# Sums of squares of a head by token quarter in four 32-column groups, the norm factor on 128x130 and spread by four DMAs

### Which function is being tuned?

```python
def finish(x, attn_o, ret_o, gr, w_out, norm2_g, w_up, w_down, final_norm_g):
    ...
    rn = ret_o * lax.rsqrt(jnp.mean(jnp.square(ret_o), -1, keepdims=True) + EPS)
    rg = rn.reshape(b, n, RET_HEADS * RET_DV) * jax.nn.silu(gr.astype(jnp.float32))
    mixed = jnp.concatenate([attn_o.astype(x.dtype), rg.astype(x.dtype)], -1) @ w_out
    ...
```

### Which lines change?

Each head's squares are summed in four matmuls of 130 tokens instead of two of 512 and 8. Each uses 32 columns of ones and writes its own 32 partitions of one bank, so that variance, root and Newton step run once on 128x130, in which every group of 32 partitions holds one token quarter. Four DMAs from SyncE then copy one row of each group to all 128 partitions and a quarter of the 520 columns, and VectorE multiplies as before. A bank filling less is used for each head. SyncE's loop over the heads is split into the first head and seven others, so that the spread of one head's factor stands among the loads of the next, ahead of the wait for the head's end; the last one stands in the loads of the output weights.

```diff
-FILLS_A, FILLS, TAKES = 14, 22, 23
+FILLS_A, FILLS, TAKES = 14, 21, 22
+TQ = 520 // QUARTERS
+SPREADS = 48 + 16 * QUARTERS
...
+            def spread_norm(i):
+
+                sp.wait_ge(s_hs, 2 * i + 2)
+                for j in range(QUARTERS):
+                    sp.dma_start(rq[:, TQ * j:TQ * j + TQ],
+                                 rk[GROUP * j:GROUP * j + 1, 0:TQ].unsqueeze(1).to_broadcast([1, P, TQ])
+                                 ).then_inc(s_spread, 16)
+
+            def head_loads(i, first=False):
                 for u in range(8):
                     off = (OFF_VR, OFF_QR, OFF_KR, OFF_GR)[u // 2]
                     load_unit(u % 2, unit_of(TILE_HEAD) + 8 * i + u, rows(w_in, u % 2, off + P * i))
                     if u == 4:
+                        if not first:
+                            spread_norm(i - 1)
                         sp.wait_ge(s_head, i + 1)
...
             def out_units(i):
                 for u in range(4):
                     load_unit(u % 2, unit_of(TILE_OUT) + 4 * i + u, rows(w_out, u % 2, 256 * i + P * (u // 2)))
+                    if (i, u) == (1, 0):
+                        spread_norm(NH - 1)
...
             def squares(i):
 
-                for n, cols in enumerate((slice(0, NP_), slice(NP_, T))):
-                    pe.wait_ge(s_sq, 2 * i + 1 + n)
-                    pe.wait_ge(s_xd, TAKES * i + bank_free(20 + n))
-                    mm(B[:, head_bank(20 + n), 0:cols.stop - cols.start], ones[:, :], rv[:, cols]).then_inc(s_xp, 1)
+                pe.wait_ge(s_sq, 2 * i + 2)
+                pe.wait_ge(s_xd, TAKES * i + bank_free(20))
+                for j in range(QUARTERS):
+                    last = mm(B[GROUP * j:GROUP * j + GROUP, head_bank(20), 0:TQ], ones[:, 0:GROUP], rv[:, TQ * j:TQ * j + TQ])
+                last.then_inc(s_xp, 1)
...
-                act.wait_ge(s_xd, TAKES * i + taken(21))
-                act_fn(rk[:, :], rv[:, :], ACT.Sqrt).then_inc(s_hs, 1)
+                act.wait_ge(s_xd, TAKES * i + taken(20))
+                act_fn(rk[:, 0:TQ], rv[:, 0:TQ], ACT.Sqrt).then_inc(s_hs, 1)
...
-                dve.wait_ge(s_spread, 48 * i + 48)
+                dve.wait_ge(s_spread, SPREADS * i + 48)
...
-                for n, cols in enumerate((slice(0, NP_), slice(NP_, T))):
-                    v.tensor_scalar(rv[:, cols], B[:, full(20 + n), 0:cols.stop - cols.start], 1.0 / P, EPS,
-                                    ALU.mult, ALU.add).then_inc(s_xd, 1)
+                v.tensor_scalar(rv[:, 0:TQ], B[:, full(20), 0:TQ], 1.0 / P, EPS, ALU.mult, ALU.add).then_inc(s_xd, 1)
...
-                dve.wait_ge(s_hs, i + 1)
-                newton(rk[:, :], rv[:, :], rq[:, :])
-                step(v.tensor_tensor(rk[:, :], rk[:, :], ro[:, :], ALU.mult))
+                dve.wait_ge(s_hs, 2 * i + 1)
+                newton(rk[:, 0:TQ], rv[:, 0:TQ], rv[:, TQ:2 * TQ], done=s_hs)
+                dve.wait_ge(s_spread, SPREADS * (i + 1))
+                step(v.tensor_tensor(rk[:, :], rq[:, :], ro[:, :], ALU.mult))
                 v.scalar_tensor_tensor(out=row(mix, i + NH), in0=rk[:, :], scalar=0.5, in1=rg[:, :],
                                        op0=ALU.mult, op1=ALU.mult).then_inc(s_head, 1)
```

More of the change, by code:

```diff
@@ L443, in build @@
                 "sample_state_stored", "sample_spread", "ret_squared", "gate_tanh",
-                "ret_sqrt", "head_done"))
+                "ret_root_and_inverse", "head_done"))
         (s_t1h, s_t1p, s_t1, s_xb, s_n2, s_n2m, s_n2v, s_n2s, s_nf, s_nfm, s_nfv, s_nfs, s_yt,
@@ L545, in _ @@
             load_unit(1, unit_of(TILE_VA) + 1, rows(w_in, 1, OFF_VA))
-            with sp.Fori(0, NH) as i:
+            def spread_norm(i):
[5 more added lines that the diff above has]
+            def head_loads(i, first=False):
                 for u in range(8):
@@ L557, in _ @@
                                      ).then_inc(s_rs, 16)
+            head_loads(0, first=True)
+            with sp.Fori(1, NH) as i:
+                head_loads(i)
             for n, (t, half) in enumerate(((0, 0), (1, 0), (0, 1), (1, 1))):
@@ L2148, in dve_head @@
                                             op0=ALU.add, op1=ALU.mult))
-                dve.wait_ge(s_hs, i + 1)
-                newton(rk[:, :], rv[:, :], rq[:, :])
-                step(v.tensor_tensor(rk[:, :], rk[:, :], ro[:, :], ALU.mult))
+                dve.wait_ge(s_hs, 2 * i + 1)
+                newton(rk[:, 0:TQ], rv[:, 0:TQ], rv[:, TQ:2 * TQ], done=s_hs)
+                dve.wait_ge(s_spread, SPREADS * (i + 1))
+                step(v.tensor_tensor(rk[:, :], rq[:, :], ro[:, :], ALU.mult))
                 v.scalar_tensor_tensor(out=row(mix, i + NH), in0=rk[:, :], scalar=0.5, in1=rg[:, :],
                                        op0=ALU.mult, op1=ALU.mult).then_inc(s_head, 1)
-            with step.loop(NH - 1, 15) as i:
+            with step.loop(NH - 1, 14) as i:
                 dve_head(i)
```

### What does the profiler show before the change?

How to read it: one execution, slowest core, us unless ns; L and a number is a source line. 1 busy time by engine, 2 the same in 40 slices (tenths; PEclk the granted TensorE clock), 3 DMA queues, 4 the chain that set the end, 5 groups by cost and what they waited for, 6 DMA issues and landing times.

```text
span 2250.2 us, 45067 instructions
## 1 busy us (share of the span) xinstructions
PE 2213.3 (98%) x17914; PEld 2178.0 (97%) x17914; DVE 1547.6 (69%) x2066; ACT 1024.9 (46%) x1310; POOL 1053.9 (47%) x800
## 2 busy tenths in 40 slices
PE   8999999999999999999999999999999999999997
PEld 7999999999999999899999999999999999999997
DVE  5789466666666634877777777777766767666687
ACT  5452233332223323666666666666434443343454
POOL 3534233333334654454455444554545454554553
PEclk9999999999999999999999999999999999999998
DMA  6535134344433446276677666777866666665632
GB/s 234 148 84 152 54 98 99 98 98 98 97 93 94 147 136 180 85 199 193 186 202 211 191 190 195 204 204 245 265 227 214 218 194 211 229 199 183 201 107 86
DMA packets 460429, 368.62 MB, mean 164 GB/s; under 512 B 20370, under 2 KB 422994, under 8 KB 459986
## 3 DMA queue, kind: packets, MB, share of 16 engines
q1 hardware_dynamic: 448850, 346.85, 52.4%
q10 hardware_dynamic: 11408, 19.38, 2.9%
HBM read 287.80 MB, written 77.80 MB: 162 GB/s over the span
## 4 chain that ended last, share of the span: by engine, by line
PE 86%; DVE 6%; DMA 2%; issue 2%; ACT 2%; POOL 0%; SPq 0%; ACTq 0%; DVEq 0%; POOLq 0%
PE psum L795 58%; PE psum L758 27%; PE psum L792 2%; DMA w_raw<-in_w_in_dram 1%; DVE score L1907 1%; DMA bs<-hidden_blocks 1%; DMA x_in<-in_x_prompt_dram 0%; DVE psum L2188 0%; POOL w_lo L686 0%; ACT w_hi L1556 0%; ACT a_hi L1307 0%; ACT w_hi L1304 0%; DMA x_transposed<-xr 0%; ACT relu_p L1307 0%; DVE ndiag L2441 0%
## 5 line engine op out<-in xcount | busy, mean ns | idle before, releaser
L719 POOL TENSOR_TENSOR w_lo<-raw,w_hi 128x512 fp32r<-128x512 f32 x512 | 671.1, 1338 | 649.0 <-ACT w_hi L1556 643.2
L795 PE MATMUL psum<-bs,w_hi 128*128 128x260 f32 x3584 | 646.2, 283 | 2.6 <-DVE xr L2313 1.4
L686 POOL TENSOR_TENSOR w_lo<-w_raw,w_hi 128x512 fp32r<-128x512 f32 (+1 forms) x268 | 358.4, 1359 | 518.7 <-ACT w_hi L1304 518.5
L758 PE MATMUL psum<-a_hi,w_hi 128*128 128x260 f32 (+2 forms) x2016 | 587.3, 291 | 3.2 <-DVE a_lo L1814 3.0
L758 PE MATMUL psum<-a_hi,w_lo 128*128 128x260 f32 (+2 forms) x2016 | 577.7, 287 | 0.0
L758 PE MATMUL psum<-a_lo,w_hi 128*128 128x260 f32 (+2 forms) x2016 | 576.1, 286 | 0.0
L795 PEld LDWEIGHTS psum<-bs,w_hi 128*128 128x128 f32 x3584 | 552.3, 188 | 3.9 <-issue 3.5
L795 PE MATMUL psum<-bs,w_lo 128*128 128x260 f32 x1792 | 506.1, 282 | 0.0
L758 PEld LDWEIGHTS psum<-a_hi,w_hi 128*128 128x128 f32 (+1 forms) x2016 | 378.9, 188 | 9.6 <-issue 4.6
L758 PEld LDWEIGHTS psum<-a_lo,w_hi 128*128 128x128 f32 (+1 forms) x2016 | 378.7, 188 | 2.6 <-issue 1.9
L758 PEld LDWEIGHTS psum<-a_hi,w_lo 128*128 128x128 f32 (+1 forms) x2016 | 378.7, 188 | 0.0
(11 more groups left out here) (338 smaller groups left out, 3568.9 us busy)
## 6 DMA issues: line engine op xcount, KB each, us to landing
raw<-in_w_up_dram SPq DMA_DIRECT2D x128, 512.0 KB, 6.8
raw<-in_w_down_dram SPq DMA_DIRECT2D x128, 512.0 KB, 4.7
bs<-hidden_blocks SPq DMA_DIRECT2D x56, 1040.0 KB, 8.3
w_raw<-in_w_in_dram SPq DMA_DIRECT2D x100, 512.0 KB, 3.7
hidden_blocks<-hc_hi SPq DMA_DIRECT2D x32, 910.0 KB, 4.5
hidden_blocks<-hc_lo SPq DMA_DIRECT2D x32, 910.0 KB, 8.6
w_raw<-in_w_out_dram SPq DMA_DIRECT2D x32, 512.0 KB, 4.1
x_transposed<-xr ACTq DMA_DIRECT2D x2, 2080.0 KB, 7.3
```

Source lines behind the costliest of these rows:

```text
L686: last = nc.gpsimd.tensor_tensor(w_lo[:, slot, part, 0:cols], w_raw[:, raw, part, 0:cols], w_hi[:, slot, part, 0:cols].bitcast(F32), ALU.s ...
L719: last = nc.gpsimd.tensor_tensor(w_lo[:, ring(n), part, :], raw[:, b, part, :], w_hi[:, ring(n), part, :].bitcast(F32), ALU.subtract)
L758: last_mm = nc.tensor.matmul(out[:, half, :], w[:, slot, k, 0:cols], a[:, k0 + k, tokens], start=(first and k == 0 and part == 0), stop=(l ...
L795: return nc.tensor.matmul(out, lhsT, rhs, start=start, stop=stop, skip_group_check=True)
```

### What were the times without the change?

| | |
|---|---|
| time, median of 3 runs | 2253.62 us (2250.59 to 2255.26) |
| the profiled execution, its time | 2252.0 us |
| its span | 2250.2 us |
| TensorE (PE) busy | 2213.3 us, 98% of the span |
| VectorE (DVE) busy | 1547.6 us, 69% |
| ScalarE (ACT), GpSimd (POOL) busy | 1024.9 us, 46%; 1053.9 us, 47% |
| share of TensorE in the chain that ended last | 86% |
| granted clock of TensorE, mean | 0.995 |

### Did it help?

Run time went up by 1.9%.

The change takes 2296.69 us (median of 4 runs, 2294.59 to 2298.17); the kernel before, on the same chip, took 2252.11 us. The ratio is 1.0193, with a 95% interval from 1.0181 to 1.0206: 44.6 us slower. The profiled execution has a span of 2296.4 us, the one before 2250.2 us.

The account below looks back on a forecast made before the run. TensorE was taken to bound the kernel, with VectorE's savings and the spread off the path. Saving some 0.5 us a head on the sums gave 2253.6 - 4.1 = 2249.5 us, range 2246 to 2254 us.

Parts of the forecast that it names:

- That TensorE's sums fall from 1.09 to about 0.57 us for a head: On TensorE, four overlapping column-group sums of 130 replace sums over 512 and 8 columns, saving some 0.5 us a head.
- the 4 us that were forecast: Whole kernel: some 0.5 us saved on TensorE's sums per head, 4 us over eight heads.
- That VectorE saves some 6 us for a head: On VectorE, the 3.40 us reciprocal and the Newton steps shrink to about a quarter, some 6 us less a head.
- That issue and landing of the spread take 4 to 5 us, priced by a 64 KB broadcast that lands in 3.0 us: Spread adds four issues and a landing, allowed 4 to 5 us; factor ready about as early, within VectorE's 3.98 us room.
- That a late spread would cost 1.5 us for a head, about 2262 us: If broadcasts land 9 us or more after the Newton step, VectorE scales v behind TensorE; slower by over 0.2%: chance 0.09.

### Why was the prediction wrong?

The main cause of the measured loss of 44.6 us: each of the four copies reads one single SBUF partition, at about 25 GB/s, so the norm factor lands 10.77 us after it is ready instead of 4 to 5 us, and VectorE, SyncE's loads and in the end TensorE wait for it. With nothing changed but the source, 32 partitions instead of one, the kernel took 2249.6 us instead of 2296.7.

The Trainium skill, SBUF — State Buffer, in its section on the DMA port swizzle, says that the rate of a DMA goes by how many of 16 ports its partitions reach, about 27.2 GB/s for each, and that four neighbouring partitions lie on one port. The runs agree for one port, with 25 GB/s from one partition and 22 from four neighbours. Four partitions that lie four apart gave 83 GB/s, less than four times that page's figure, and there the measurement decides. By that page's figure the 266 KB of a head take 9.8 us over one port at a time, an estimate; VectorE's wait in the trace was 10.77 us.

Point by point:

- *That TensorE's sums fall from 1.09 to about 0.57 us for a head.* Right: 0.56 us. With 32 source partitions instead of one this is what is left of the change. The step from head to head falls from 58.3 to 57.64 us and the time by 0.19% (ratio 0.9981, from 0.9972 to 0.9991), close to the 4 us that were forecast.
- *That VectorE saves some 6 us for a head.* Right: from the start of the reciprocal to the end of the Newton step it was 8.0 us before (385.76 to 393.8) and is 2.2 us after (393.56 to 395.8).
- *That issue and landing of the spread take 4 to 5 us, priced by a 64 KB broadcast that lands in 3.0 us.* This is the step that failed: VectorE waited 10.77 us for the factor. The price came from a copy that reads DRAM, and a copy that reads one SBUF partition was taken to be like it. Four such copies also follow each other at the same slow rate, so one landing is not their price. With 32 source partitions the wait was 4.17 us, as forecast, and VectorE then sat idle for 5.43 us until TensorE had turned the next head's v (3.98 us in the kernel before).
- *That a late spread would cost 1.5 us for a head, about 2262 us.* The mechanism is the one that came, for copies 9 us late or more, but its size was four times too small. The wait for v alone was of that size (9.8 us over seven heads). Missing were the weight loads that SyncE holds back until the head's end (moving them ahead of that wait took 23 us off the change's time), the wait of 8.5 us after the last head, and the half clock after idle time (2.7 us there, and about 4 us behind waits in three of the seven heads).

### What carries over to other kernels?

Price a copy by what it reads as well as by what it writes. A row spread from one SBUF partition to 128 ran at 25 GB/s, and 266 KB landed 10.8 us after they were ready; where several partitions hold the same row, let the copy read many of them that are not neighbours, which here made the same bytes land in 4.2 us. Before a result is allowed to come later, look at everything that waits for it: here a load queue in strict order stood behind the same signal, and it cost about as much as the engine whose lateness could be seen.

### What did the runs show of the hardware that was not expected?

A busy DMA engine need not be moving much: in the change the 16 engines showed a share of 0.6 to 0.7 at 25 GB/s, in the run with four neighbours 0.1 to 0.2 at 22 GB/s. Here the share told little of the rate. More source partitions can also make things worse: four neighbours gave 2316.8 us where one partition gave 2296.7. And a wait of TensorE can cost more than its length: after 8.5 us of idle time the granted clock was 0.50, and 6.0 us of matmuls ran at it. Behind seven waits of 2.2 to 2.5 us it fell three times, to 0.61 in the stretch shown, and stayed at 1.00 four times; what told them apart was not found.
